# Preparing the first RWKV block inside the SSD and mLSTM chunk loop, and placing vector work of the output rows elsewhere

### What is the reference?

```python
def _trunk_layer(x, mod, p, states, grid_w):
    ...
    u = h @ p['w_in']
    u_ssd, u_rwkv, u_ml = _split(u, [SSD_COLS, RWKV_COLS, MLSTM_COLS])
    ...
    y_ssd, n_ssd = _ssd_mixer(...)      # chunked scan, two directions
    y_rwkv, n_rwkv = _rwkv_mixer(...)
    y_ml, (n_c, n_n, n_m) = _mlstm_mixer(...)
    y = jnp.concatenate([y_ssd, y_rwkv, y_ml], axis=-1) @ p['w_out']
    x = x + g1 * y
    ...
def _rwkv7_scan(r, w, k, v, kk, a, s0):
    def step(S, inp):
        r_t, w_t, k_t, v_t, kk_t, a_t = inp
        sa = jnp.einsum('bhij,bhj->bhi', S, kk_t)
        S = (S * w_t[:, :, None, :] - sa[..., None] * (kk_t * a_t)[:, :, None, :]
             + v_t[..., None] * k_t[:, :, None, :])
        return S, jnp.einsum('bhij,bhj->bhi', S, r_t)
```

### Which lines change?

In the SSD and mLSTM loop, `prep_scan(0, ...)` for d = 0 and d = 1 moves from chunk 4 to chunks 2 and 3, both `decays(0, d)` go on ScalarE between the fourth and fifth bank of exponentials of chunk 4, and `chunk_keys(0)` on GpSimd goes ahead of the last gate and waits for the SSD outputs instead of the mLSTM ones. On TensorE the turns and the diagonal products of d = 0 come ahead of `mlstm_back(4)` and of the turns of d = 1; the filler products `warm` there go from 6 to 2 and from 4 to none; the first two row banks come ahead of the last `chunk_states`. On VectorE the scaling, gating and `y_low` operations of RWKV blocks 2 to 4 move to other places, one or two at a time, and the `y_low` of two tiles goes behind the centring of the RWKV output. (Indentation is reduced by 16 columns; blocks that only move are cut.)

```diff
@@ -927,16 +927,15 @@
...
             gate(c - 2)
-        for c in range(NC - 2, NC):
-            gate(c)
-    def chunk_keys(k):
+        gate(NC - 2)
+    def chunk_keys(k, ds):
...
-            pool.wait_ge(s["num_mm"], at["num_mm"] + NC)
+            pool.wait_ge(s["y_mm"], at["y_mm"] + NC)
             pool.wait_ge(s["rw_ready"], at["rw_ready"] + 1)
-        for d in range(2):
+        for d in ds:
             b, i = units[d], 2 * k + d
...
@@ -966,7 +965,8 @@
...
-        chunk_keys(0)
+        chunk_keys(0, range(2))
+        gate(NC - 1)
         for c in range(NC):
...
@@ -975,7 +975,7 @@
...
             if k < NC - 1:
-                chunk_keys(k + 1)
+                chunk_keys(k + 1, range(2))
         gates()
...
@@ -1321,16 +1321,6 @@
...
-    token_major(0)
-    states_turned()
...
@@ -1353,6 +1343,20 @@
...
+    token_major(0)
+    states_turned()
+    for c in range(NC):
+        if c < NC - 1:
+            token_major(c + 1)
+        else:
+            pe.wait_ge(s["ta_act"], at["ta_act"] + 4 * NC)
+            qk_products(0)
+            pe.wait_ge(s["rx_in"], at["rx_in"] + 16)
+            for i in range(2):
+                w_rows(0, i)
+        chunk_states(c)
...
@@ -1445,10 +1449,8 @@
...
-    pe.wait_ge(s["rx_in"], at["rx_in"] + 16)
     pe.wait_ge(s["cs_read"], at["cs_read"] + NC)
-    for i in range(3):
-        w_rows(0, i)
+    w_rows(0, 2)
     for c in range(NC):
...
@@ -1469,7 +1471,7 @@
...
             w_rows(c + 1, 2)
-    warm(6, 2)
+    warm(2, 2)
...
@@ -1478,7 +1480,8 @@
...
     for k in range(NC):
-        for d in range(2):
+        def turns(d):
...
@@ -1490,14 +1493,11 @@
...
             ins.then_inc(s["rw_t"], 1)
-        for d in range(2):
+        def diagonal(d):
...
             rk, wk = b["RK"][k % 2], b["wk"]
-            if i == 0:
-                mlstm_back(NC - 1)
-                warm(4, 2)
-                pe.wait_ge(s["yt_read"], at["yt_read"] + NC)
             pe.wait_ge(s["rw_feat"], at["rw_feat"] + i + 1)
...
@@ -1513,6 +1513,17 @@
...
+        turns(0)
+        if k == 0:
+            diagonal(0)
+            mlstm_back(NC - 1)
+        turns(1)
+        if k == 0:
+            pe.wait_ge(s["yt_read"], at["yt_read"] + NC)
+        else:
+            diagonal(0)
+        diagonal(1)
...
@@ -2179,27 +2190,6 @@
...
-    for c in range(NC):
-        for i in range(6):
-            act.wait_ge(s["bc_mm"], at["bc_mm"] + 6 * c + i + 1)
...
@@ -2214,8 +2204,32 @@
...
-    for d in range(2):
-        decays(0, d)
+    for c in range(NC):
+        for i in range(6):
+            if c == NC - 1 and i == 4:
+                act.wait_ge(s["qk_mm"], at["qk_mm"] + NC)
+                act.wait_ge(s["ec_read"], at["ec_read"] + 3 * (NC - 1))
+                for d in range(2):
+                    decays(0, d)
+            act.wait_ge(s["bc_mm"], at["bc_mm"] + 6 * c + i + 1)
...
@@ -2845,8 +2859,8 @@
...
             scaled_queries(c + 1)
-        else:
-            prep_scan(0, range(2))
+        if NC - 3 <= c < NC - 1:
+            prep_scan(0, (c - NC + 3,))
         normalise(c)
...
@@ -2925,15 +2939,22 @@
...
             ins.then_inc(s["rw_masked"], 1)
+        def mlstm_gated(f):
+            v.tensor_tensor(U[:, MV + f, :], U[:, MV + f, :], U[:, MO + f, :],
+                            ALU.mult).then_inc(s["y_done"], 1)
+        def mlstm_scaled(f):
+            return y_scale(MV + f, "mlstm_norm_g", f, ring_rows(lay)[:, f])
         adds(0, 1)
-        if k == NC - 1:
-            for f in range(2):
-                v.tensor_tensor(U[:, MV + f, :], U[:, MV + f, :], U[:, MO + f, :],
-                                ALU.mult).then_inc(s["y_done"], 1)
         if k == 1:
...
         adds(1, 2)
+        if k == 3:
+            ssd_scaled((2, 3))
+        if k == 4:
+            mlstm_gated(0)
         adds(2, 3)
...
@@ -2945,23 +2966,13 @@
...
                                 1).broadcast_to((P, 2, 2, P)), ALU.mult).then_inc(s["rw_rbt"], 1)
-        if k == 3:
-            ssd_scaled([3])
+        if k == 4:
+            mlstm_gated(1)
+            y_low(0)
         for l in range(2):
...
             adds(3 + l, 5 + 2 * l)
-            if l == 0 and k == 2:
-                dve.wait_ge(s["yn_in"], at["yn_in"] + 16 * 4)
-                ssd_scaled(range(2))
-            if l == 0 and k == 3:
-                for f in range(2):
-                    ins = y_scale(MV + f, "mlstm_norm_g", f, ring_rows(lay)[:, f])
-                ins.then_inc(s["dve_step"], 1)
-                dve.wait_ge(s["dve_step"], step())
-            if l == 0 and k == 4:
-                for n in range(4):
-                    y_low(n)
         b = units[1]
...
@@ -2969,8 +2980,23 @@
...
                               s["rhs_dve"], 1)
+            if n == 0 and k == 2:
+                dve.wait_ge(s["yn_in"], at["yn_in"] + 16 * 4)
+                ssd_scaled([0])
+            if n == 0 and k == 3:
+                mlstm_scaled(0).then_inc(s["dve_step"], 1)
+            if n == 0 and k == 4:
+                y_low(1)
             dve.wait_ge(s["sa_mm"], at["sa_mm"] + 4 * k + 2 * n + 2)
             v.tensor_scalar(b["NSA"][e], PS[e, 6, 0:256], -1.0, None, ALU.mult).then_inc(s["sa_dve"], 1)
+        if k == 2:
+            ssd_scaled([1])
+        if k == 3:
+            dve.wait_ge(s["dve_step"], step())
+            mlstm_scaled(1).then_inc(s["dve_step"], 1)
+            dve.wait_ge(s["dve_step"], step())
+        if k == 4:
+            y_low(2)
         for d in range(2):
...
@@ -2991,10 +3017,7 @@
...
             chunk_start(k + 1)
-        if k == 2:
-            ssd_scaled([2])
-    for n in range(4, 6):
-        y_low(n)
+    y_low(3)
...
@@ -3017,6 +3040,8 @@
...
         centre(BT_ + n, 2 * n, 3 + n)
+    for n in range(4, 6):
+        y_low(n)
...
     dve.wait_ge(s["g_read"], at["g_read"] + 4)
...
```

More of the change, by code:

```diff
@@ L1322, in qk_products @@
                         ins.then_inc(s["qk_mm"], 1)
-                    token_major(0)
-                    states_turned()
-                    for c in range(NC):
-                        if c < NC - 1:
-                            token_major(c + 1)
-                        else:
-                            pe.wait_ge(s["ta_act"], at["ta_act"] + 4 * NC)
-                            qk_products(0)
-                        chunk_states(c)
                     def row_bank(n):
@@ L2180, in y_squares, with decays @@
                         A(U[:, Z:Z + 4, ck(c)], U[:, XS:XS + 4, ck(c)], ACT.Square).then_inc(s["ysq_ready"], 1)
+                    def decays(k, d):
+                        b, i = units[d], 2 * k + d
+                        act.wait_ge(s["rs_dve"], at["rs_dve"] + i + 1)
+                        if k:
+                            act.wait_ge(s["rw_feat"], at["rw_feat"] + i - 1)
+                            act.wait_ge(s["rw_last"], at["rw_last"] + i - 1)
+                            if k > 1:
+                                act.wait_ge(s["sp_ready"], at["sp_ready"] + i - 3)
+                        A(b["e2"], b["c"], ACT.Exp, scale=ISQE)
+                        A(b["e1"], b["c"], ACT.Exp, scale=-ISQE)
+                        A(b["e3"], b["e3"], ACT.Exp, scale=-ISQE)
+                        A(EMID[:, 2 * d:2 * d + 2], MID[:, 2 * d:2 * d + 2], ACT.Exp, scale=-ISQE).then_inc(s["rs_exp"], 1)
                     for c in range(NC):
                         for i in range(6):
+                            if c == NC - 1 and i == 4:
[3 more added lines that the diff above has]
+                                    decays(0, d)
                             act.wait_ge(s["bc_mm"], at["bc_mm"] + 6 * c + i + 1)
```

### What does the profiler show before the change?

The page is one execution under the profiler, slowest core; times in us unless marked ns, Lnnn a source line. Parts: engine busy times, 40 slices in busy tenths (PEclk is TensorE's granted clock), DMA queues, the critical chain, the costliest instruction groups (busy, mean ns, idle before and its releaser), DMA issues.

```text
span 2092.3 us, 47807 instructions
## 1 busy us (share of the span) xinstructions
PE 1973.7 (94%) x20520; PEld 1833.5 (88%) x20520; DVE 1317.6 (63%) x2049; ACT 893.3 (43%) x1701; POOL 775.1 (37%) x603
## 2 busy tenths in 40 slices
PE   7999999898999999999979999989889999999998
PEld 6999865788898999999979987658879989999998
DVE  5754448677679888831238452676676898888122
ACT  5535455344355444521154354544343544445221
POOL 6332245334333444333313321742352243433331
PEclk7999999999999999999989999999999999999999
DMA  8554210000122222344335432000102222332221
GB/s 275 163 167 125 79 22 2 22 29 3 54 74 74 85 81 82 97 141 135 84 91 182 146 109 67 9 15 10 29 25 61 71 71 81 94 89 76 76 74 68
DMA packets 255271, 169.42 MB, mean 81 GB/s; under 512 B 23872, under 2 KB 228222, under 8 KB 255062
## 3 DMA queue, kind: packets, MB, share of 16 engines
q1 hardware_dynamic: 254835, 166.32, 26.7%
q10 hardware_dynamic: 227, 0.07, 0.0%
HBM read 162.21 MB, written 4.15 MB: 80 GB/s over the span
## 4 chain that ended last, share of the span: by engine, by line
PE 78%; DVE 11%; ACT 7%; issue 2%; POOL 1%; DMA 1%; SPq 0%; another core or an unknown queue 0%; DVEq 0%; ACTq 0%; POOLq 0%
PE PS L1126 12%; PE PS L1127 12%; PE PS L1128 12%; PE PS L1821 7%; PE PS L1822 7%; PE PS L1823 7%; PE PS L1537 5%; PE PS L1084 2%; ACT arena L2189 1%; DVE U_r L3207 1%; PE PS L1564 1%; PE PS L1192 1%; DVE U L2818 1%; PE PS L1659 1%; DVE arena L2745 1%
## 5 line engine op out<-in xcount | busy, mean ns | idle before, releaser
L781 POOL TENSOR_TENSOR ring_r<-ring,whi_r 128x1024 fp32r<-128x1024 f32 (+1 forms) x128 | 311.9, 2438 | 682.9 <-ACT whi_r L2018 682.9
L1126 PE MATMUL PS<-rwp_r,whi_r 128*128 128x320 f32 x1440 | 456.3, 317 | 12.7 <-DVE arena_r L2480 4.6
L1128 PE MATMUL PS<-rwp_r,ring_r 128*128 128x320 f32 x1440 | 448.5, 311 | 0.0
L1127 PE MATMUL PS<-U_r,whi_r 128*128 128x320 f32 (+1 forms) x1048 | 323.9, 309 | 0.0
L1126 PEld LDWEIGHTS PS<-rwp_r,whi_r 128*128 128x128 f32 x1440 | 273.7, 190 | 26.5 <-issue 19.5
L1127 PE MATMUL PS<-arena_r,whi_r 128*128 128x320 f32 (+1 forms) x904 | 283.2, 313 | 0.0
L1128 PEld LDWEIGHTS PS<-rwp_r,ring_r 128*128 128x128 f32 x1440 | 274.0, 190 | 0.0
L2018 ACT ACTIVATE whi_r<-ring 128x1024 fp32r<-128x1024 f32 (+1 forms) x128 | 131.2, 1027 | 295.2 <-PE PS L1128 295.1
L1127 PEld LDWEIGHTS PS<-U_r,whi_r 128*128 128x128 f32 x1048 | 196.9, 188 | 0.3
L2476 DVE TENSOR_TENSOR arena<-arena 128x640 f32<-128x640 f32 x32 | 61.2, 1913 | 214.4 <-ACT arena L1957 214.0
L1127 PEld LDWEIGHTS PS<-arena_r,whi_r 128*128 128x128 f32 x904 | 173.3, 192 | 0.2
(11 more groups left out here) (506 smaller groups left out, 4971.2 us busy)
## 6 DMA issues: line engine op xcount, KB each, us to landing
ring<-in_ffn_w SPq DMA_DIRECT2D x120, 512.0 KB, 3.8
rwp<-in_ada_w SPq DMA_DIRECT2D x64, 512.0 KB, 4.8
ring<-in_w_in SPq DMA_DIRECT2D x50, 512.0 KB, 4.7
U<-in_ada_w SPq DMA_DIRECT2D x16, 512.0 KB, 8.7
ring<-in_w_out SPq DMA_DIRECT2D x16, 512.0 KB, 3.9
arena<-in_ada_w SPq DMA_DIRECT2D x16, 512.0 KB, 4.7
ring<-in_ffn_w SPq DMA_DIRECT2D x16, 384.0 KB, 3.3
out<-arena SPq DMA_DIRECT2D x5, 512.0 KB, 3.1
```

Of the source, the lines that this page charges most:

```text
L781: g.tensor_tensor(rings_r[:, slot_of[n], 0:size(n), :], slot(n)[:, 0:size(n), :], whis[:, q % 2, 0:size(n), :].bitcast(F32), ALU.subtract) ...
L1126: mm(out, w[0][:, k, :], hi[:, cols], start=start, stop=False)
L1127: mm(out, w[0][:, k, :], lo[:, cols], start=False, stop=False)
L1128: return mm(out, w[1][:, k, :], hi[:, cols], start=False, stop=stop)
```

### What were the times without the change?

| | |
|---|---|
| time, median of 3 | 2095.49 us (2094.98 to 2096.34) |
| the profiled execution's own time | 2094.3 us |
| its span in the profile | 2092.3 us |
| PE (TensorE matmul) busy | 1973.7 us (94%) |
| DVE (VectorE) busy | 1317.6 us (63%) |
| ACT (ScalarE) busy | 893.3 us (43%) |
| POOL (GpSimd) busy | 775.1 us (37%) |
| chain that ended last | PE 78%, DVE 11%, ACT 7%, issue 2%, POOL 1% |

### What happened to the run time?

The edit hardly moved the run time (-0.49%).

| | before | changed |
|---|---|---|
| median | 2095.49 us (13 executions, 2087.24 to 2098.84) | 2083.54 us (13 executions, 2079.17 to 2094.36) |
| ratio to before | 1 | 0.9951, 95% interval 0.9935 to 0.9966 |
| the profiled execution's own time | 2094.3 us | 2079.6 us |
| span in the profile | 2092.3 us | 2077.9 us |

The change makes the kernel faster by 0.49% (0.34% to 0.65%), 10 to 12 us. The executions of the changed kernel spread over 15 us, and their time goes with TensorE's granted clock (the mean share of its full clock): the four whose granted clock is 0.973 to 0.975 took 2086 to 2094 us, the nine at 0.977 to 0.981 took 2079 to 2085 us. The profile is of an execution at 0.981, near the short end of the spread, so the traces show where time goes and the medians say how much.

What follows compares the result with a forecast made beforehand. No engine is full; a chain hopping between engines sets the end. Per layer 3 us at the start of RWKV plus 10 us from VectorE's operations make 13 us, 26 us for two layers: 2069.5 us, range 2060 to 2084 us.

Steps and rivals of the forecast that it cites:

- VectorE's operations in the RWKV blocks: RWKV blocks 2 to 4: scalings, gatings and low parts hold the chain for 15.2 us; 10 us a layer kept as gain.
- the earlier preparation of block 0: Start of RWKV: scans and exponentials leave the path, keys start about 4.9 us sooner; net about 3 us a layer.
- overhang: RWKV blocks 2 to 4: moved operations, gatings most, outlast their idle waits; with waiting additions, 15.2 us cut to 10 us.
- charged the exponentials 0.8 us: Chunk 4: four more exponentials twice ahead of the last weights, taken off the 3.5 us gain at the start of RWKV.
- the two early row banks, put at nothing: Row banks ahead of the last chunk states: the prediction gives them no term, neither gain nor cost.
- The rival named was the clock: From 370 us, less filler: low clock some 17 us longer a layer, about 2103 us; chance of slower 0.04.

### Why was the prediction right about the direction and forecast twice the gain?

The forecast was a gain of 26 us, 2069.5 us, with 20 us from VectorE's operations in the RWKV blocks and 6 us from the earlier preparation of block 0. Measured was a gain of 12 us, 2083.54 us.

**Main cause of the gain: VectorE's operations.** The forecast said that scalings, gatings and low parts stood on the chain (the sequence of work that sets the end) for 15.2 us a layer and that 10 us of it would be won. The mechanism was right, the term too large. With these operations moved alone the kernel took 2082.98 us, 12.5 us less than before, as much as the whole measured gain. On top of the moved preparation they were worth 16 us (2099.38 to 2083.54 us, and 2090.97 to 2074.75 us without the early row banks); in the traces of the changed kernel the RWKV blocks became 7.0 and 8.3 us shorter. So the term of 20 us measured 12.5 to 16. The rest is accounted for in part: a scaling put into a wait of 1.11 us took 1.44 us while GpSimd ran products of its own, and in block 4 the chain now meets ScalarE's high part and weight splits, 2.6 us, which the gatings had covered. The forecast did take 5 us off for overhang and for waits of the additions themselves, but as a round sum, without asking which engine would end each wait once the operation was gone.

**The preparation of RWKV block 0.** The forecast said that the scans and exponentials leave the path and a gate and some exponentials join it, net 3 us a layer. That held, as a size: with only this moved, and the two row banks in their old place, the kernel took 2090.97 us, 5.4 us less than the kernel before measured beside it (by the ratio of the executions 1 to 7 us), and the traces give 2.7 us a layer between chunk 2 and the first mask of RWKV. But the scans were not free in their new place: in chunk 2 TensorE's wait for the weights grew from 0.32 to 1.82 us, with two scan operations taking 2.03 us beside GpSimd's products where the same pair took 0.73 us in chunk 3. The forecast had assumed that they vanish, and had charged the exponentials 0.8 us, where the trace shows 0.4 us (from the first weights of chunk 4 to the adding of its SSD outputs 7.82 us instead of 7.39 us).

**The step that failed: the two early row banks, put at nothing.** Of the 14 us between forecast and result this is the larger part. The forecast left the banks out of its sum altogether. With the preparation in its old place and VectorE's operations moved they change nothing (2083.30 us with them, 2082.98 us without). With the preparation moved they cost: taking them back out of the changed kernel gave 2074.75 us against 2083.54 us, ratios 0.9910 (0.9891 to 0.9929) and 0.9951 (0.9935 to 0.9966), and taking them out of the kernel with only the preparation moved gave 2090.97 us against 2099.38 us, ratios 0.9980 (0.9966 to 0.9993) and 1.0016 (0.9999 to 1.0033). Two pairs, 8 to 9 us each by the medians (of 4 to 13 executions), 7 to 9 us by the ratios. The kernel without the banks misses the forecast by 5 us, about what VectorE's term was too large by.

**Where the traces show the loss.** In the changed kernel the way from the first weights of chunk 0 to those of chunk 2 took 30.3 us in both layers, before 26.9 us. These 6.8 us close the gap between the 20.7 us that the traces show as won further on and the 14.4 us between the two profiled spans. TensorE, with two banks made early, idled 1.73 and 1.02 us around its fourth bank; the first 16 outputs of chunk 0 then took 1.78 us instead of 1.09 us at a granted clock of 0.83 over 10 us (before 0.96); ScalarE and the fifth weights came 1.2 us later; and VectorE's key product, now just behind a GpSimd product, took 2.30 us instead of 1.48 us. Over all profiles, with the banks early five of eight layers took 30.3 us, two 28.8 us and one 27.0 us; with the banks late six of eight took about 27 us and two 30.3 us. So the early banks make this loss more frequent, and do not cause it by themselves.

**The rival named was the clock, in the wrong place.** It was expected to stay low from 370 us on, where the filler was shortened. There it did not: the granted clock of that window rose from 0.80 to 0.93 in layer 1 and was 0.80 in layer 2, as before; in each of the four kernels with the preparation moved one layer had 0.93 and the other 0.80. With the scans put back late and the filler short the window was granted 0.66 and the kernel took 2089.20 us. That the early keys are what makes the shorter filler affordable is likely from this, but no run has the filler alone put back. The rival's price was also off: a stretch that is 17 us long at half the clock loses 8.5 us a layer, not 17, which would have given about 2086 us and not 2103. The clock bit in the chunk loop instead, in chunk 0 as said, and in chunk 3 in some profiles. In that of the kernel with the preparation and the banks but no move on VectorE, chunk 3, right behind the lengthened wait, ran at a granted clock of 0.67, its 72 products took 9.11 us instead of 6.05 us, and chunks 2 and 3 together took 34.29 us instead of 28.51 us.

**What stays open.** That the cost of the banks is the cost of such falls of the clock fits the executions: where the preparation and the banks are both moved, the times spread over 15 to 18 us and go with the mean granted clock (0.973 to 0.975: 2086 to 2094 us, 0.977 to 0.981: 2079 to 2085 us for the changed kernel), and where only one of them is moved, all but one of 18 lie within 7 us of their kernel's shortest. It is no proof: the kernel before spreads over 11 to 13 us itself. The profile of the changed kernel caught no fall in chunk 3, and one profile without the banks did have one, in layer 1; and the kernel with the banks and only VectorE's operations moved had the 30.3 us in both layers and lost nothing in its median. So that the banks cost only together with the moved preparation is shown by the times; that they do it by the clock is argued from a few profiles. Why the two must meet, and which part of the preparation (scans, keys, order on TensorE or filler) it takes, is not known, as no run separates them.

### What carries over to other kernels?

Price every part of a change, also the one that looks like a free head start: here two banks of row products made early took back all that the earlier preparation had won (2099.38 us with both, 2090.97 us without the banks, 2095.5 to 2096.4 us with neither), and only together with it. When an operation leaves the chain, look for what each other engine does in that stretch and count only up to the next of them. A wait put on TensorE can cost more than its length: 1.82 us of idle time was followed by half the clock in some profiles and by nothing in others. So one profile is not enough; compare the spread of the times and their granted clocks. And look ahead of the stretch that a change is aimed at: 6.8 us were lost in chunks 0 and 1, where only two banks of products had moved.

### What did the runs show of the hardware?

With eight filler products of 512 columns less around the start of RWKV and the keys early, the granted clock of 25 us was 0.80 or 0.93, where it had been 0.80; with the keys 4 us later it fell to 0.66 in both layers, with TensorE idle 3.88 us ahead of a group. In chunk 3 an idle time of 1.82 us, after a loop already full of short waits, was followed by half the clock in one profile and by the full clock in another of the same instructions up to there, at 351.89 and 351.95 us.

The same VectorE scaling of 128x640 took 0.87 us with GpSimd idle and 1.44 us with GpSimd in a product of its own. Which of two products starts first decides who is held up: VectorE's key product of 128x1280, started 0.05 us ahead of a GpSimd product of 128x130, took 1.48 us and the GpSimd product 1.70 us instead of 0.41 us; started 0.10 us behind a GpSimd product of 128x512, it took 2.30 us.
